# Moving a third token block's key maxima into the query stage, integer steps into PSUM, and the start of the spreading from block 52 to block 44

## The edit

PART_A falls from 52 to 44, and with it the block at which ScalarE takes the exponentials and the one where the rests change engine. The first-level maxima of a third token block (block 1) are found during the queries. The integer steps (cp_at), the row maximum and the reciprocal sums are kept in PSUM, and the subtraction of the row maximum stands ahead of the comparisons. Rows of block 3 in the third and fourth part of the search: 12 and 12 become 14 and 12; the early rows behind it: 8 become 10. Gather k of the first ones stands behind rest 6 + k, where it stood behind rest 14 + k. One product of the transposed weights is read from PSUM directly.

```diff
@@ -94,7 +94,7 @@
 FEW_STEP = NU // TOK_STEP
-PART_A = 52
+PART_A = 44
 EXP_AT = PART_A - 5
@@ -126,8 +126,10 @@
-SEARCH_ROWS = ((0,) * 12, (0,) * 12, (1,) * 12, (1,) * 12)
-EARLY_ROWS = 8
+IN_QUERIES = 3
+SEARCH_ROWS = ((0,) * 7, (0,) * 7, (2,) * 7, (1,) * 12)
+SEARCH_AT = ((14, 10), (25, 14))
+EARLY_ROWS = 10
 FIRST_ROWS = sum(map(sum, SEARCH_ROWS)) + EARLY_ROWS
@@ -181,13 +183,13 @@
-    used = [base + 5 * k // 4 for base, rows in zip((17, 31), SEARCH_ROWS[2:]) for k in range(sum(rows))]
+    used = [base + span * k // sum(rows) for (base, span), rows in zip(SEARCH_AT, SEARCH_ROWS[2:]) for k in range(sum(rows))]
     used += [PART_A - 6] * EARLY_ROWS + [b for b in range(PART_A, EB + V_ACT) for _ in range(act_rows(b))]
...
     for k in range(U_ROWS):
-        due = 14 + k if k < FIRST_ROWS else max(first[-1], used[k] - 5)
+        due = 6 + k if k < FIRST_ROWS else max(first[-1], used[k] - 5)
         behind = row_behind(k)
-        first.append(due if behind is None else max(due, used[behind] + 2))
+        first.append(due if behind is None else max(due, used[behind] + (3 if k < FIRST_ROWS else 2)))
     placed = [[k for k in range(U_ROWS) if first[k] == b] for b in range(REST_DVE)]
@@ -347,11 +349,10 @@
         cand = at("cand", rB + 8 * K, [PH, CAND])
-        tv = [at(f"tv{i}", rB + 2 * K * i, [2, PH, TOPK]) for i in range(2)]
-        ti = [at(f"ti{i}", rB + 2 * K * i + K, [2, PH, TOPK], U32) for i in range(2)]
-        tif = at("tif", rB + 4 * K, [2, PH, TOPK])
-        cpf = at("cpf", rB + 5 * K, [2, PICKS])
-        cp_at = at("cp_at", rB + 6 * K, [5, PICKS], U32)
+        tv = [at(f"tv{i}", rB + 2 * K * i, [2, PH, TOPK]) for i in range(IN_QUERIES)]
+        ti = [at(f"ti{i}", rB + 2 * K * i + K, [2, PH, TOPK], U32) for i in range(IN_QUERIES)]
+        tif = at("tif", rB + 10 * K, [2, PH, TOPK])
+        cpf = at("cpf", rB + 11 * K, [2, PICKS])
         w_stage = at("w_stage", rF, [2, EB, CHUNK])
@@ -417,6 +418,10 @@
         eq = ps[:, 2:6, :].rearrange("p b n -> p (b n)").rearrange("p (h k a) -> p h k a", h=PH, k=TOPK)
+        cp_at = ps[:, 2, :].bitcast(U32).rearrange("p (r k) -> p r k", r=4)
+        cp_low = ps[:, 3, 0:PICKS].bitcast(U32)
+        top_of = ps[:, 3, PICKS:PICKS + PH]
+        sums_of = ps[:, 3, 0:TB * PH]
@@ -524,7 +529,7 @@
         per_rest = 4 + 5 * (1 + PH) + 5 + 5 + 1 + 2 * 3 + 1
-        search_steps = PH * 5 * (1 + 4) + (TB - 2) * per_first + TB * per_rest
+        search_steps = PH * 5 * (1 + 2 * IN_QUERIES) + (TB - IN_QUERIES) * per_first + TB * per_rest
@@ -1600,7 +1605,7 @@
                     dve.wait_ge(s_taken, m + 1)
-                    best_keys(TOP_ORDER[0:2], (0, 1), [(m // 2, 0), (m // 2, 1)], lambda: None)
+                    best_keys(TOP_ORDER[0:IN_QUERIES], range(IN_QUERIES), [(m // 2, 0), (m // 2, 1)], lambda: None)
@@ -1626,7 +1631,7 @@
             def search(tb, k, between):
-                if tb not in TOP_ORDER[0:2]:
+                if tb not in TOP_ORDER[0:IN_QUERIES]:
                     best_keys((tb,), (k,), [(h, a) for h in range(PH) for a in range(2)], between)
@@ -1643,15 +1648,17 @@
                                        ALU.logical_shift_right))
-                step(dve.tensor_tensor(cp_at[:, 4, :], cp[:], cp_at[:, 3, :], ALU.bitwise_and))
+                step(dve.tensor_tensor(cp_low, cp[:], cp_at[:, 3, :], ALU.bitwise_and))
                 step(dve.tensor_copy(cpf[:, 0, :], cp[:]), False)
-                step(dve.tensor_copy(cpf[:, 1, :], cp_at[:, 4, :]), False)
+                step(dve.tensor_copy(cpf[:, 1, :], cp_low), False)
                 step(dve.tensor_copy(tif[:, 1, :, :], ti[k][:, 1, :, :]), False)
...
-                step(dve.tensor_copy(sm[:, 0:PH], first[:, :, 0]))
+                step(dve.tensor_copy(top_of, first[:, :, 0]))
+                step(dve.tensor_tensor(picks[:, 2, tb, :].rearrange("p (h k) -> p h k", h=PH), first,
+                                       top_of.unsqueeze(2).broadcast_to([P, PH, TOPK]), ALU.subtract))
                 for half in range(2):
@@ -1662,8 +1669,6 @@
                     between()
-                step(dve.tensor_tensor(picks[:, 2, tb, :].rearrange("p (h k) -> p h k", h=PH), first,
-                                       sm[:, 0:PH].unsqueeze(2).broadcast_to([P, PH, TOPK]), ALU.subtract))
@@ -1677,7 +1682,7 @@
             for i, tb in enumerate(TOP_ORDER):
-                search(tb, i % 2, rows_between(SEARCH_ROWS[i]))
+                search(tb, i % IN_QUERIES, rows_between(SEARCH_ROWS[i]))
                 if tb == TD:
@@ -1690,10 +1695,10 @@
             dve.wait_ge(soft_step, 1)
-            dve.reciprocal(sm[:], sm[:]).then_inc(soft_step, 1)
+            dve.reciprocal(sums_of, sm[:]).then_inc(soft_step, 1)
             dve.wait_ge(soft_step, 2)
             pw = picks[:, 2, :, :].rearrange("p b (h k) -> p (b h) k", h=PH)
-            dve.tensor_tensor(pw, pw, sm[:].unsqueeze(2).broadcast_to([P, TB * PH, TOPK]), ALU.mult).then_inc(soft_step, 1)
+            dve.tensor_tensor(pw, pw, sums_of.unsqueeze(2).broadcast_to([P, TB * PH, TOPK]), ALU.mult).then_inc(soft_step, 1)
             dve.wait_ge(soft_step, 3)
@@ -1705,8 +1710,7 @@
             dve.tensor_scalar(w_f32[:], ps[:, 4, 0:ND], W_SCALE, None, ALU.mult).then_inc(ptr_taken, 1)
-            dve.wait_ge(ptr_taken, 3)
-            dve.tensor_copy(picks_h[:, 2, :, :], twice(w_f32[:])).then_inc(ptr_taken, 1)
+            dve.tensor_scalar(picks_h[:, 2, :, :], twice(ps[:, 4, 0:ND]), W_SCALE, None, ALU.mult).then_inc(ptr_taken, 1)
             dve.wait_ge(ptr_taken, 4)
```

## The program it belongs to

```python
q = (h @ w_q).reshape(b, n, PEER_HEADS, PEER_D_KEY)          # 8 heads, 2 halves of 128
s1 = einsum(q[..., :half], keys1); s2 = einsum(q[..., half:], keys2)   # 128 scores each
v1, i1 = lax.top_k(s1, 16);  v2, i2 = lax.top_k(s2, 16)      # first level
cand = v1[..., :, None] + v2[..., None, :]                   # 256 candidates
top_v, top_i = lax.top_k(cand, 16)                           # second level
ids = i1[top_i // 16] * 128 + i2[top_i % 16];  wts = softmax(top_v)
act = einsum('td,tkd->tk', h, u[ids]);  coef = wts * gelu(act)
out = einsum('tk,tkd->td', coef, v[ids])
```

## Where the time went without the edit

| what | value |
| --- | --- |
| time, median of 3 | 1489.5 us (1488.29 to 1495.95) |
| span of the profiled execution | 1485.6 us |
| PE busy | 1456.9 us (98%) |
| DVE busy | 1273.9 us (86%) |
| PE and DVE busy in 300 to 380 (queries) | 80.0 and 56.7 us of 80 |
| PE and DVE busy in 400 to 560 (search beside products) | 160.0 and 157.6 us of 160 |
| PE busy in 560 to 600, granted clock of its two halves | 29.6 us of 40; 0.83 and 0.91 |
| first-level rounds of token block 1 in the chain, 448.2 to 472.4, less 5 rows of 1.22 | 18.1 us |
| from a search's last index round to its first comparison in PSUM, four token blocks | 4.6, 4.7, 6.7, 8.5 us |

### One profiled run, no edit

The page is one execution under the profiler, slowest core; times in us unless marked ns, Lnnn a source line. Parts: engine busy times, 40 slices in busy tenths (PEclk is TensorE's granted clock), DMA queues, the critical chain, the costliest instruction groups (busy, mean ns, idle before and its releaser), DMA issues.

```text
span 1485.6 us, 22151 instructions
## 1 busy us (share of the span) xinstructions
PE 1456.9 (98%) x8175; PEld 1287.2 (87%) x8175; DVE 1273.9 (86%) x2537; ACT 578.5 (39%) x877; POOL 489.8 (33%) x389
## 2 busy tenths in 40 slices
PE   8999999999999997999999999999999999999998
PEld 4888878788999997999999999988888888888886
DVE  5797778676899998899999977798888989898986
ACT  4422334522333333444544533343333333333333
POOL 0220100010678885444434433322232323232310
PEclk9999999999999998999999999999999999999999
DMA  9862423233469985799999989998999999999993
GB/s 376 314 245 86 151 78 114 71 87 141 151 220 326 302 283 179 268 337 373 377 386 372 329 298 407 382 396 313 364 349 374 350 359 361 359 347 362 359 333 128
DMA packets 160552, 423.58 MB, mean 285 GB/s; under 512 B 16480, under 2 KB 65376, under 8 KB 160480
## 3 DMA queue, kind: packets, MB, share of 16 engines
q1 hardware_dynamic: 76224, 195.53, 36.5%
q0 software_dynamic: 44352, 161.50, 29.7%
q10 hardware_dynamic: 39904, 65.69, 12.6%
HBM read 377.30 MB, written 45.36 MB: 284 GB/s over the span
## 4 chain that ended last, share of the span: by engine, by line
PE 80%; DVE 17%; issue 1%; ACT 1%; DMA 1%; POOL 0%; SPq 0%; ACTq 0%; DVEq 0%
PE ps L1867 25%; PE ps L1869 24%; PE ps L1868 24%; PE ps L2275 3%; DVE rows L1625 2%; DVE ps L1657 1%; DVE ps L1661 1%; DVE picks L1663 1%; PE ps L2213 1%; DMA ada_w<-w_ada 1%; DVE tv L1583 1%; DVE tv L1586 1%; DVE ti L1587 1%; DVE ti L1584 1%; DVE s_all L1585 1%
## 5 line engine op out<-in xcount | busy, mean ns | idle before, releaser
L1867 PE MATMUL ps<-hT_hi,ws_hi 128*128 128x368 f32 (+1 forms) x976 | 336.9, 345 | 4.4 <-POOL ws_lo L711 3.2
L1868 PE MATMUL ps<-hT_lo,ws_hi 128*128 128x368 f32 (+1 forms) x976 | 331.1, 339 | 0.0
L1869 PE MATMUL ps<-hT_hi,ws_lo 128*128 128x368 f32 (+1 forms) x976 | 331.0, 339 | 0.0
L1867 PE MATMUL ps<-vs_hi,coef_hi 128*128 128x512 f32 x768 | 298.9, 389 | 1.9 <-DVE coef_lo L1826 1.9
L1869 PE MATMUL ps<-vs_hi,coef_lo 128*128 128x512 f32 x768 | 298.8, 389 | 0.0
L1868 PE MATMUL ps<-vs_lo,coef_hi 128*128 128x512 f32 x768 | 298.8, 389 | 0.0
L1068 ACT ACTIVATE vs_hi<-blk_raw 128x1024 fp32r<-128x1024 f32 x128 | 135.6, 1059 | 282.7 <-PE ps L1869 279.7
L726 POOL DMA_INDIRECT rows<-v_nat,ids x128 | 135.0, 1054 | 324.3 <-DVE ps L1771 293.8
L726 POOL DMA_INDIRECT rows<-u_nat,ids x128 | 161.9, 1265 | 219.0 <-DVE sp_act L1625 191.9
L1823 DVE TENSOR_TENSOR vs_lo<-blk_raw,vs_hi 128x1024 fp32r<-128x1024 f32 x128 | 156.6, 1223 | 61.7 <-ACT vs_hi L1068 61.2
L1012 ACT ACTIVATE ws_hi<-blk_raw 128x1024 fp32r<-128x1024 f32 x102 | 108.1, 1060 | 234.5 <-PE ps L1869 215.3
(11 more groups left out here) (343 smaller groups left out, 2284.2 us busy)
## 6 DMA issues: line engine op xcount, KB each, us to landing
blk_raw<-u_t SPq DMA_DIRECT2D x128, 512.0 KB
blk_raw<-v_nat SPq DMA_DIRECT2D x128, 512.0 KB
g_dram<-g_buf ACTq DMA_DIRECT2D x124, 192.0 KB
grp_g<-g_dram ACTq DMA_DIRECT2D x31, 768.0 KB
w_dram<-w_stage SPq DMA_DIRECT2D x32, 512.0 KB
grp_w<-w_dram ACTq DMA_DIRECT2D x31, 512.0 KB
part_w<-w_ada POOLq DMA_DIRECT2D x24, 512.0 KB, 5.9
raw<-w_in SPq DMA_DIRECT2D x20, 512.0 KB, 6.0
```

What stands on the lines that cost most here:

```text
L1867: pe.matmul(o, lh, rh, start=start, stop=False, skip_group_check=True)
L1868: pe.matmul(o, lh, rl, start=False, stop=False, skip_group_check=True)
L1869: return pe.matmul(o, ll, rh, start=False, stop=stop, skip_group_check=True)
```

## Forecast, written ahead of the run

It took the loss to sit at the end of the search, where transposes of the picks start 13.7 us late. 13.7 given back against 14.5 lost early made about +1 us, 1490 us, range 1479 to 1500.

## On the chip

New time over old: 1.0048, so close to no change.

The changed kernel takes 1495.84 us (median of 9; 1494.27 to 1500.65) against 1489.16 us before (median of 9): a ratio of 1.0048, 95% interval 1.0034 to 1.0061. It is about 6.7 us slower, where +1 us was forecast: inside the range (1479 to 1500) and in its slower half. The profiled execution of the changed kernel has a span of 1492.4 us.

What follows compares the result with a forecast made beforehand.

Steps and rivals of the forecast that it cites:

- The step at block 7: Products, early: first gather waits for picks, rest 7 ends near 420, TensorE wants it at 409; 11 us idle, 3.5 lower clock.
- Block 43 comes at 567, behind the search, so nothing more is lost there: At the transposes of the picks: TensorE, already late, reaches block 43 at 567, after the search, with no further loss.
- The last early row ends near 554: End of the search on VectorE: the last early row, which ended at 582.91 + 1.13, would end near 554.
- the saving of the integer steps in PSUM: Search on VectorE: integer steps with their casts, 24.5 us over four blocks, would take an estimated 10 in PSUM.
- the earlier subtraction: Search on VectorE: moving the subtraction of the row maximum would give some 4 us.
- The search asked for 8 blocks earlier: Picks wanted 32 us earlier, at 553; with the last early row near 554, that alone would leave a lag of about 5.
- 13.7 given back: End of the search: the 13.7 us by which the transposes of the picks started late (7.2 + 3.2 waits, 3.3 clock) would vanish.
- VectorE falls behind over the queries, 1498: Strongest way to slower: VectorE, 75 of 80 us filled, delays TensorE in the queries by another 8 us; slower overall 0.23.

## Review

### Why the prediction was right in its sum and wrong in some of its terms

**The main cause.** The kernel became 6.7 us slower (1495.84 against 1489.16 us) because GpSimd works in order and the change put its first gather behind its part of block 6 (the rest, the low part of the block of u). The gather waits 21.6 us for the picks of token block 3, the rest of block 7 waits behind it, and TensorE stands 12.8 us at block 7 and loses 2.8 us more at the lower clock (granted 0.50 and 0.79 in the next 8 us). A second wait of 3.2 us falls where ScalarE takes the exponentials. Together they put the transposes of the picks 20.4 us behind an unbroken run of blocks of 4.0 us (the lag), where it was 13.7, and the difference is the loss. With only this placement put into the old kernel the time rose to 1499.89 us. With the changed kernel's gathers placed past both kinds of wait, for the picks and for the buffer that a gathered row takes over from the row nine gathers before (its slot), and the spreading of weights from block 52 again, it fell to 1478.59 us, with a single wait of 2.9 us left. That shows that the place of the gathers costs these 17 us. It does not show that the early wait alone does: with that wait taken away and the spreading left at 44, by gathers behind rests 12 to 41, the kernel took 1495.31 us, since other waits took its place.

**What was luck.** The forecast was +1 us and the measured change +6.7, inside the range. The wait at block 7 was read nearly as it came. But the prediction put the end of the search 5 us behind an unbroken run of blocks, and it came 15 us behind it. That error didn't show only because the wait at block 7 and its clock (15.6 us), and then ScalarE, kept TensorE away until the picks were there.

**The step at block 7, "rest 7 ends near 420, TensorE wants it at 409, 11 us idle and 3.5 of clock": right.** It ended at 422.0 and the idle time was 12.8. The indices came at about 418.3 and not at 416, since VectorE, with a third block's maxima in the queries, began the search at 391.5 and not at 389.4; before the change it was 387.1. The clock cost 2.8.

**"Block 43 comes at 567, behind the search, so nothing more is lost there": wrong by 3.2 us and some 1.6 of clock.** The failed step is that ScalarE was left out. At block 39 it loads a table (1.28 us), takes the exponentials, issues eight small copies of indices one after another (6.2 us) and loads the other table again (1.28 us), and the Gelu of the next block comes late. Its timeline in the changed kernel:

```profile
558.78 1.28 ACT L1093 ACT_TABLE_LOAD   x1 [0.39 <-ACT g_buf L1032]
560.07 0.63 ACT L1093 ACTIVATE picks<-picks 128x512 f32<-128x512 f32 x1
560.11 4.92 ACTq L1096 DMA_DIRECT2D few_row_ids<-few_ids  x6
```

What the copies and what the loads cost TensorE each wasn't tried by a run. The wait did not depend on the search, whose last pick was ready at 553.2, before ScalarE came to it at 558.8. It showed with the spreading put back to block 52 (2.6 us) and with the gathers placed past their waits as well (2.9 us). The Trainium skill, "ScalarE: Activation LUTs", section "What ACT_TABLE_LOAD costs", gives 1283 ns for such a load, and the trace agrees with 1.28 us; the drain of some 1380 ns that it adds doesn't show here, the exponentials starting at 560.07, right behind the load.

**"The last early row ends near 554": wrong by 12.4 us, it ended at 566.8.** The rows gathered ahead for the sparse token block are VectorE's last work before it finishes the picks. This term did not set the time, but it matters for what the change could reach. Some 2 us are the later start of the search. The larger part is the saving of the integer steps in PSUM, taken as 14.5 us (24.5 to 10), and of the earlier subtraction, taken as 4. From a search's last index to its first comparison the four blocks took 12.6 us with the subtractions in it (1.2), in place of 24.5 without them (6.8). That alone saves 18.7 us, as forecast. But the waits of VectorE beside GpSimd moved on: the eight comparisons together rose from 19.5 to 24.9 us, and the steps that add the first-level maxima to candidates from 5.0 to 8.8. So 18.5 us were expected of the two and 9.5 came.

Two rows of VectorE and GpSimd in the changed kernel, from their timelines:

```profile
473.20 4.58 DVE L1664 TENSOR_TENSOR ps<-cpf,row_start 128x2048 f32<-128x2048 f32 x1
```

```profile
473.20 2.42 POOL L716 TENSOR_TENSOR ws_lo<-blk_raw,ws_hi 128x1024 fp32r<-128x1024 f32 x1
475.78 2.83 POOL L731 DMA_INDIRECT rows<-u_nat,ids  x1 [0.16 <-issue]
```

The comparison, 2.30 us when it stands alone, took 4.58 where it began with a rest of 2.42; 2.42 + 2.30 is 4.7. In the old kernel, where the integer steps read SBUF, they had taken such waits (2.19, 2.38 and twice 3.18 us for steps that take 0.23 to 0.29). The Trainium skill, "SBUF — State Buffer", section "Who interferes with whom", says that a tensor_tensor with both inputs in SBUF contends with GpSimd's reads; both inputs of the comparison lie in SBUF, and the trace agrees.

**The search asked for 8 blocks earlier, "that alone would leave a lag of about 5": wrong, it is about 15.** The change asked for the picks 32 us earlier, at 553, and VectorE has them at 568.5, from its timeline in the changed kernel:

```profile
565.55 1.22 DVE L1630 CUSTOM_DVE_ANT_0 rows<-rows,ps 128x1024 f32<-128x1024 f32 x1 [0.65 <-DMA rows<-u_nat,ids]
567.80 0.69 DVE L1701 TENSOR_TENSOR picks<-picks,ps 128x512 f32<-128x512 f32 x1
```

With the gathers placed past their waits, the spreading from 52 took 1478.59 us and from 44 it took 1503.75. Up to 9.9 us of that difference are the late placing of the last rows in that run; by the trace, some 16 us of lag would be left without it, since ScalarE, too, stood 8.7 us for the end of the search and TensorE 13.5 us for ScalarE.

**"13.7 given back": only because the early wait paid for it.** The prediction took the old lag of 13.7 us, with its waits for GpSimd at the end of the search, as gone once TensorE is late. So it was in the changed kernel. But when the early wait was taken away there, by gathers behind rests 12 to 41, waits of 2.1 and 9.4 us for slots came in its place and the time stayed, 1495.31 us. I had not seen this either before the runs: for these gathers I had expected 1490.5 us, and 1481 with the spreading from 52, where it took 1496.45.

**"VectorE falls behind over the queries, 1498": it didn't happen.** TensorE was busy without a gap from 300 to 381 with VectorE at 71.7 us in place of 57.4.

### What to carry to other kernels

Where one in-order engine both feeds the busiest engine and waits for a third one, each waiting instruction in its stream can become a wait of the busiest engine; here the places of the gathers alone moved the time from 1495.58 to 1478.59 us. Put such an instruction behind the time at which its condition holds, for every condition (its data and the freeing of its slot), read from the trace, and check again when the stages move. When one such wait is removed, look for the next in the same stream before judging what the removal was worth. And where two engines get in each other's way, taking one step out of it can move the wait to the next: of 18.7 us saved on VectorE's integer steps and subtractions, 9.2 came back in the comparisons and additions behind them.

### What the runs showed of the hardware that I had not expected

- The issue of a gather by GpSimd, 0.95 us as a rule, took 2.83 us at 475.78 to 478.61, beside the comparison of VectorE that ended at 477.78, and 2.75 us at 550.19 in the run with gathers behind rests 12 to 41, beside another comparison (549.84 to 552.13). In the changed kernel all four gathers of the search that took over 2.7 us (at 432.75, 441.71, 475.78 and 546.56) ran beside a comparison; one that began 0.03 us before a comparison (484.73) took 0.95. That the comparison is the cause wasn't tried by a run of its own.
- The eight copies of indices that ScalarE issues took 6.2 us of its queue, 558.84 to 565.03, more than both table loads together (2.6 us).
- The lower clock can come after work has resumed. Behind the wait of 2.11 us at 515.75, in the run with gathers behind rests 12 to 41, the matmuls first took their usual 0.33 us, and from 517.23 on 0.51 us, while TensorE was busy without a gap.
